# v of the dilated heads made with tokens on partitions, two head pairs per product; q and k kept in token order

## The chip, the cores and the metric

The kernel runs on one core of one Trainium2 chip. The metric is the device time of one execution in microseconds; smaller is better.

## The reference

Two layers of a hybrid encoder trunk over 512 tokens of 1024 channels in float32, then a last RMSNorm. Every layer makes all branch inputs and gates with one projection. Cut to what matters here:

```python
def dilated_attention(q, k, v):                 # patterns (128, 1), (512, 4), (2048, 16); blocks of 128 queries
    ...
        for off in offsets:
            idx = pos[:, None] + off[None, :]
            s = jnp.einsum('bhqd,bhqnd->bhqn', q_blk, jnp.take(kt, clip(idx), axis=2)) * scale
            lse = jax.nn.logsumexp(jnp.where(valid, s, NEG_INF), axis=-1, keepdims=True)
            outs.append(jnp.einsum('bhqn,bhqnd->bhqd', jnp.exp(s - lse), v_sel))
        wts = jax.nn.softmax(jnp.stack(lses, axis=0), axis=0)
        return jnp.sum(wts * jnp.stack(outs, axis=0), axis=0)

def hybrid_layer(x, ...):
    h = rms_norm(x, g)
    z = h @ w_in                                # 1024 -> 3712 columns
    aq, ak, av, ag, bq, bk, bv, bg, ca, cb, cg = jnp.split(z, splits, axis=-1)
    ya = neighbourhood_attention(aq, ak, av, rpb) * silu(ag)            # 4 heads of 64
    yb = dilated_attention(rotary(bq), rotary(bk), bv) * silu(bg)       # 6 heads of 64
    yc = conformer_conv(ca, cb, ...) * silu(cg)                         # 384 channels, 31 taps
    return x + concatenate([ya, yb, yc]) @ w_out
```

## The kernel before

**Layout.** x lies transposed: channels on partitions, in 8 blocks of 128, and the 512 tokens along the free dimension. The projection is cut into 29 input tiles of 128 output channels (`IN_TILES`), followed in each layer by 3 pointwise tiles of the convolution and 8 tiles of `w_out`; c counts these 40 tiles. Products are made in three parts: each operand is split into a high and a low f32r part, and `products` (line 611) issues hi·hi, lo·hi and hi·lo for each of the 8 blocks, 24 products of 128x128 by 512 columns to a tile. The weights are stationary and the activations move, so an output tile has channels on partitions and tokens along the free dimension.

**Weights.** Five slots (`SPL`), tile c in slot c % 5. The first 9 tiles of a layer (`PRE`) are read by SP and split by ScalarE and VectorE. Of every later tile, Pool loads the high part with a cast as soon as tile c - 5 is done (`load_hi`, line 1081), ScalarE writes its negative into the low slot, and Pool adds the full weights to it by an accumulating DMA (`load_lo`). Pool runs these in one queue with the second half of the rotary product (`rotate`, line 1118).

**Order.** After the 9 first tiles every layer runs through slots n = 0 to 42. In slot n TensorE does one half of input tile 9 + n // 2, then score products for the next units every fourth slot (`scores`, line 713), the transposes of the probabilities of unit n - 2 (`turn`, line 753) and, in slots 10, 18 and 26, the value products of a dilated pair (`values`, line 769, with the far blocks in line 787 and the near ones in line 792). VectorE puts in each slot the maxima, reciprocals, emptying of the tiles (`empty_tile`, line 1222), gates and two to four taps of the depthwise convolution (line 1318).

**Dilated heads.** Heads go in pairs (128 channels). A unit is one head and one block of 128 queries. Its 384 score columns are 256 near keys, and 128 far keys of the query's class (token number modulo 4). q, k and v of dilated pairs are stored by class, `(r a)` with r the class and token 4a + r: VectorE permutes them while it empties the tile (`scaled_by_class`, line 1217, with the norm's factors in class order in `rstd_c`). The near keys are then 4 x 32 columns, twice.

**v.** TensorE needs v with tokens on partitions. VectorE scales the tile into `vT`, transposes it in blocks of 32x32 (line 1257, and line 1259 for blocks shifted by half a block), SP stores the result to HBM in four pieces (`store_v`, line 505) and loads it back in eight (`load_v`, line 511: `v` for near and `v_far` for far blocks, lines 519 and 521). SP runs its queue in order: among other things it holds the swaps of rotary halves (`swap`, line 498), which wait for their tile. v of pair g is stored in slots 4, 12 and 16 and loaded in slots 5, 13 and 17.

Of the kernel before, what the change touches and what calls it, by code (L numbers as in the profile page):

```python
# [56 lines left out]
N_IN = len(IN_TILES)  # L57
PRE = 9
# [8 lines left out]
assert N_CH % SPL == 0  # L67

# [26 lines left out]
NEAR_LO = [min(max(P * b - REACH, 0), SEQ - NEAR) // CLASSES for b in range(QT)]  # L95
# [48 lines left out]
def build(nc, xT, w_in, w_pw, w_out, prm, gfin, nabias, lncnt, rope, out):  # L144
    with ExitStack() as ctx:
# [21 lines left out]
        v = sb("v", [P, 2, 4, NA_BLOCKS * BLK])  # L167
        v_far = sb("v_far", [P, 2, 4, CLASSES * BLK])
        vs = sb("vs", [P, SEQ + CLASSES * NA_BLOCKS * BLK])
        vT, vB = vs[:, 0:SEQ], vs[:, SEQ:]  # L170

        v_way = nc.dram_tensor("v_way", (DEPTH, PAIRS, BLK, P // BLK, CLASSES * NA_BLOCKS * BLK), F32, kind="Internal").ap()
# [17 lines left out]
        rstd_c = sb("rstd_c", [P, SEQ])  # L190
# [77 lines left out]
        dve_own = sem("dve_own")  # L268
        v_blocks = sem("v_blocks")
        v_stored = sem("v_stored")  # L270
# [81 lines left out]

        def bank_of(c):

            return sc[c % 2] if c in (2, 3) else acc[c % 2]
# [37 lines left out]
        V_STORED = 16 * QUADS  # L393

        def v_moves(g):

            return 2 * QUADS if g < DPAIRS else QUADS
# [5 lines left out]
        V_STORES = {4: 0, 12: 1, 16: 2, 23: 3, 31: 4}  # L403
        V_LOADS = {5: 0, 13: 1, 17: 2, 24: 3, 36: 4}
# [11 lines left out]
        def by_chunk(t):  # L416

            return t.rearrange("p (r m t) -> p r m t", r=CLASSES, t=BLK)

        def v_columns(g):  # L420

            return CLASSES * NA_BLOCKS * BLK if g < DPAIRS else SEQ

        def by_class(t):

            return t.rearrange("p (r a) -> p r a", r=CLASSES)

# [4 lines left out]
        def near_block(b, half):  # L432

            first, odd = divmod(NEAR_LO[b] + PCLS * half, PCLS)
            return first + (QT if odd else 0)
# [10 lines left out]
        def p_turned(q):  # L446

            return vs[:, 0:2 * SEQ] if q == 2 else (prob[:, 2:4, :], sq, None, zc)[q][:, :, :].rearrange("p r t -> p (r t)")
# [28 lines left out]
        def _(sp):  # L477
# [27 lines left out]
            def store_v(l, g):  # L505
                sp.wait_ge(v_blocks, PAIRS * l + g + 1)
                for i in range(QUADS):
                    n = v_columns(g)
                    sp.dma_start(v_way[l, g, :, i, 0:n], vB[BLK * i:BLK * (i + 1), 0:n]).then_inc(v_stored, 16)

            def load_v(l, g):
                sp.wait_ge(v_stored, V_STORED * (PAIRS * l + g + 1))
                if PAIRS * l + g >= 2:
                    sp.wait_ge(pv_done, PAIRS * l + max(g - 1, 0))
                for j in range(QUADS):
                    to = v[BLK * j:BLK * (j + 1), g % 2]
                    if g < DPAIRS:
                        t = v_way[l, g].rearrange("p i (r c) -> r p i c", r=CLASSES)[j]
                        sp.dma_start(to[:, :, :], t).then_inc(v_moved[g % 2], 16)
                        t = v_way[l, g].rearrange("p i (r m c) -> m p (i r) c", r=CLASSES, c=BLK)[j]  # L520
                        sp.dma_start(v_far[BLK * j:BLK * (j + 1), g % 2].rearrange("p i (r c) -> p (i r) c", r=CLASSES), t)\
                            .then_inc(v_moved[g % 2], 16)
                    else:
# [41 lines left out]
            for l in range(DEPTH):  # L565
# [4 lines left out]
                for n in range(UNITS):  # L570
                    c, ends = tile_at(n)
                    if ends and (r := rope_of(c)) is not None:
                        swap(l, r)
# [308 lines left out]
        def _(act):  # L882
# [119 lines left out]
            for l in range(DEPTH):  # L1002
# [22 lines left out]
                for n in range(SLOTS):  # L1025
# [4 lines left out]
                    if 0 < n <= UNITS:  # L1030
                        norm(l, n - 1)
# [650 lines left out]
```

## Time and profile before

| | us |
|---|---|
| median of 2 runs (lowest, highest) | 520.72 (518.14, 523.31) |
| the profiled execution | 523.56 |
| its span, first to last instruction | 521.8 |
| TensorE busy / VectorE / ScalarE / Pool | 504.3 / 363.3 / 244.7 / 164.7 |
| granted TensorE clock, mean | 0.993 |

Rows name a line, an engine (PE is TensorE, PEld its loads of stationary operands, DVE VectorE, ACT ScalarE, POOL GpSimd, SPq the DMA queue of SP), the tile written and the tiles read. Durations of TensorE's products overlap, as they are pipelined: what one costs is the distance between starts.

### The profile page before, as it was taken

The numbers are of one execution on the slowest core, as the hardware profiler recorded it, in microseconds if no ns is written. First come the engines' busy times: TensorE is split into PE (matmuls) and PEld (weight loads), VectorE is DVE, ScalarE is ACT, GpSimd is POOL, SyncE is SP. The second block draws the span as 40 slices with busy tenths as digits, with TensorE's granted clock in tenths as the row PEclk, the third lists the DMA queues.
The fourth block names the chain that finished last, engine by engine and source line by source line (L and its number), as shares of the span: only waits on it lengthen the run. The fifth ranks groups of instructions, "written<-read, shape, count | busy, mean of one in ns | idle before, by whom it ended". The sixth has DMA issues, their size and how long they took to land.

```text
span 521.8 us, 10087 instructions
## 1 busy us (share of the span) xinstructions
PE 504.3 (97%) x3902; PEld 405.7 (78%) x3902; DVE 363.3 (70%) x741; ACT 244.7 (47%) x483; POOL 164.7 (32%) x224
## 2 busy tenths in 40 slices
PE   8999999599999999999999999999999999999995
PEld 7888777487877777778888888778778787778883
DVE  6979787769995486621457978777999757752415
ACT  6712256346465575522543123655455555752224
POOL 0114233122123656533421223332111445663201
PEclk9999999899999999999999999999999999999998
DMA  8725679929998698999613277896799789899973
GB/s 287 301 71 131 157 182 264 213 68 222 227 212 223 144 265 185 239 219 304 149 41 101 62 181 176 198 210 137 197 253 235 179 204 264 217 226 224 225 184 161
DMA packets 57423, 100.93 MB, mean 193 GB/s; under 512 B 20640, under 2 KB 34464, under 8 KB 57376
## 3 DMA queue, kind: packets, MB, share of 16 engines
q0 software_dynamic: 19648, 62.93, 52.8%
q1 hardware_dynamic: 37440, 37.17, 24.9%
q8 instruction: 31, 0.51, 0.4%
q10 hardware_dynamic: 288, 0.19, 0.2%
q14 instruction: 16, 0.13, 0.1%
HBM read 84.92 MB, written 5.90 MB: 174 GB/s over the span
## 4 chain that ended last, share of the span: by engine, by line
PE 72%; DMA 10%; DVE 9%; issue 3%; SPq 3%; POOL 2%; ACT 1%; POOLq 0%; DVEq 0%; ACTq 0%
PE acc L619 17%; PE acc L620 16%; PE acc L621 16%; DMA sq<-sq 4%; PE sc L728 4%; DMA w_lo<-w_out 3%; PE tp L761 3%; DMA w_hi<-w_in 2%; DVE ub L1318 2%; DVE y L1318 2%; PE misc L792 2%; PE sc L681 1%; SPq L503 1%; PE sc L682 1%; PE sc L683 1%
## 5 line engine op out<-in xcount | busy, mean ns | idle before, releaser
L619 PE MATMUL acc<-act_hi,w_hi 128*128 128x512 f32 x480 | 194.3, 405 | 0.7 <-DMA w_lo<-w_out 0.7
L620 PE MATMUL acc<-act_hi,w_lo 128*128 128x512 f32 x480 | 187.6, 391 | 0.0
L621 PE MATMUL acc<-act_lo,w_hi 128*128 128x512 f32 x480 | 187.2, 390 | 0.0
L619 PEld LDWEIGHTS acc<-act_hi,w_hi 128*128 128x128 f32 x480 | 90.2, 188 | 22.4 <-issue 3.9
L621 PEld LDWEIGHTS acc<-act_lo,w_hi 128*128 128x128 f32 x480 | 90.2, 188 | 19.8
L620 PEld LDWEIGHTS acc<-act_hi,w_lo 128*128 128x128 f32 x480 | 90.3, 188 | 17.1 <-issue 0.5
L887 ACT ACTIVATE w_lo<-w_hi 128x1024 fp32r<-128x1024 f32 (+1 forms) x62 | 62.1, 1001 | 67.0 <-DMA w_hi<-w_out 39.9
L1318 DVE SCALAR_TENSOR_TENSOR y<-ub,par,y 128x512 f32<-128x512 f32 x90 | 68.7, 763 | 0.0
L1090 POOL DMA_DIRECT2D w_lo<-w_in x40 | 36.0, 900 | 100.0 <-ACT w_lo L887 99.4
L949 ACT ACTIVATE prob<-prob,nmx 128x384 f32<-128x384 f32 (+1 forms) x80 | 45.3, 566 | 46.7 <-DVE nmx L1340 46.7
L1318 DVE SCALAR_TENSOR_TENSOR ub<-ub,par 128x512 f32<-128x512 f32 x84 | 63.6, 757 | 0.0
L954 ACT ACTIVATE prob<-prob,rden 128x384 f32<-128x384 f32 (+1 forms) x80 | 45.0, 564 | 29.9 <-DVE rden L1356 29.9
L1118 POOL TENSOR_TENSOR sq<-sq,cs 128x512 f32<-128x512 f32 x12 | 17.4, 1449 | 76.2 <-DMA sq<-sq 76.2
L962 ACT ACTIVATE pT<-tp 128x384 f32<-128x384 f32 x48 | 23.1, 480 | 31.1 <-PE tp L761 30.8
L1085 POOL DMA_DIRECT2D w_hi<-w_in x40 | 25.7, 642 | 30.8 <-PE acc L621 30.8
L1340 DVE CUSTOM_DVE_ANT_0 prob<-sc,cnt 128x384 f32<-128x384 f32 x48 | 25.2, 552 | 9.8 <-PE tp L761 5.2
L728 PE MATMUL sc<-k,q 64*32 64x256 f32 (+1 forms) x1024 | 27.8, 341 | 0.0
L1090 POOL DMA_DIRECT2D w_lo<-w_out x16 | 14.2, 889 | 40.5 <-ACT w_lo L887 34.4
L761 PE MATMUL tp<-ident,prob 128*128 128x128 f32 x144 | 24.4, 279 | 2.3 <-ACT pT L962 2.1
L728 PEld LDWEIGHTS sc<-k,q 64*32 64x32 f32 x1024 | 18.0, 106 | 9.8 <-issue 7.1
L761 PEld LDWEIGHTS tp<-ident,prob 128*128 128x128 f32 x144 | 17.1, 140 | 10.8 <-issue 7.0
L1411 DVE TENSOR_TENSOR w_lo<-pT,w_hi 128x1024 fp32r<-128x1024 f32 (+3 forms) x23 | 23.1, 1022 | 2.7 <-ACT w_hi L896 1.5
(149 smaller groups left out, 707.5 us busy)
## 6 DMA issues: line engine op xcount, KB each, us to landing
w_hi<-w_in POOLq DMA_DIRECT2D x40, 512.0 KB, 6.6
w_lo<-w_in POOLq DMA_DIRECT2D x40, 512.0 KB, 7.0
w_hi<-w_out POOLq DMA_DIRECT2D x16, 512.0 KB, 6.8
w_lo<-w_out POOLq DMA_DIRECT2D x16, 512.0 KB, 7.3
pT<-w_in SPq DMA_DIRECT2D x15, 512.0 KB, 3.6
v<-v_way SPq DMA_DIRECT2D x40, 112.0 KB, 5.3
sq<-sq SPq DMA_DIRECT2D x48, 64.0 KB, 4.0
v_way<-vs SPq DMA_DIRECT2D x24, 112.0 KB, 5.2
```

What stands on the lines that cost most here:

```text
L619: nc.tensor.matmul(to[:, :], w_hi[:, slot, k, :], a_hi[:, k, :], start=i == 0, stop=False)
L620: nc.tensor.matmul(to[:, :], w_lo[:, slot, k, :], a_hi[:, k, :], start=False, stop=False)
L621: last = nc.tensor.matmul(to[:, :], w_hi[:, slot, k, :], a_lo[:, k, :], start=False, stop=i == K - 1)
L728: return nc.tensor.matmul(sc[2 * (b % 2) + h][rows, first:end], queries[own, g % 2, b * P + BLK * r:b * P + BLK * (r + 1)], keys_of(keys[o ...
L761: last = nc.tensor.transpose(tp[:, i * P:(i + 1) * P], prob[:, n % PROBS, i * P:(i + 1) * P], ident[:, :])
L887: nc.scalar.activation(w_lo[:, c % SPL, 0:K, :], w_hi[:, c % SPL, 0:K, :].bitcast(F32), ACT.Copy, scale=-1.0).then_inc(neg_ready, 1)
L949: nc.scalar.activation(p_of(n), p_of(n), ACT.Exp, scale=-1.0, bias=nmx[:, n % 4:n % 4 + 1], accum_out=den[:, n % 4:n % 4 + 1]).then_inc(e_ ...
L954: nc.scalar.activation(p_of(n), p_of(n), ACT.Copy, scale=rden[:, n % 4:n % 4 + 1]).then_inc(p_ready, 1)
L1085: pool.dma_start(w_hi[:, c % SPL, 0:K, :], src).then_inc(whi_in[c % SPL], 16)
L1090: pool.dma_start(w_lo[:, c % SPL, 0:K, :], src, accum_op=ALU.add).then_inc(wlo_in[c % SPL], 16)
L1318: ins = nc.vector.scalar_tensor_tensor(out=dst, in0=src, scalar=w, in1=dst, op0=ALU.mult, op1=ALU.add)
L1340: nc.vector.tensor_tensor_reduce(out=p_of(n), in0=sc[n % 4][:, 0:w], in1=add, scale=-1.0, scalar=3e38, op0=ALU.add, op1=ALU.min, accum_out ...
```

## The change

1. **v of dilated pairs.** In the tiles `("bv", j)` the activations are now the stationary operand, one block of 128 tokens at a time, and the weights move. Pairs 0 and 1 form a group (`V_GROUPS`): their weight tiles lie in neighbouring slots, and a product has 256 columns. Tiles 9 and 10 each hold two of the four token blocks of both pairs. Pair 2 is alone: tile 16 holds four token blocks of 128 columns. To have the group's tiles side by side, ("ca", 2) and ("bv", 1) change places, 9 and 14.
2. **Emptying.** VectorE scales a token block with the norm's factor of each partition, straight into `v`. The scaling by class and the transposes fall away for dilated pairs.
3. **Shifted and far blocks.** The two near blocks shifted by 64 tokens are made by ScalarE, with two copies across halves of the partitions (`mix`). The far blocks, which gather the tokens of a class, are made by one store to HBM and one load. Stores of pairs 0 and 1 go in slot 4, loads in 4, 8 and 18.
4. **Token order.** q and k of dilated pairs stay in token order. Query blocks and far keys are read with a step of 4 elements, near keys in one or two contiguous runs (`NEAR_RUNS`); `rstd_c` goes.
5. **Slots.** Tile c now lies in slot (c + 1) % 5, and the load that follows a tile of a group waits until the group's last tile is done.

```diff
 IN_TILES = [("cb", 0), ("bq", 0), ("ca", 0), ("bk", 0), ("cb", 1), ("ca", 1), ("bq", 1), ("cb", 2), ("bk", 1),
-            ("ca", 2), ("bv", 0), ("bq", 2), ("bg", 0),
-            ("bk", 2), ("bv", 1), ("bg", 1), ("bv", 2),
+            ("bv", 0), ("bv", 1), ("bq", 2), ("bg", 0),
+            ("bk", 2), ("ca", 2), ("bg", 1), ("bv", 2),
             ("aq", 0), ("ak", 0), ("av", 0), ("bg", 2),
             ("aq", 1), ("ak", 1), ("av", 1), ("ag", 0),
             ("ag", 1), ("cg", 0), ("cg", 1), ("cg", 2)]
 PART_AT = {"aq": 0, "ak": 256, "av": 512, "ag": 768, "bq": 1024, "bk": 1408, "bv": 1792, "bg": 2176,
            "ca": 2560, "cb": 2944, "cg": 3328}
...
+def slot_of(c):
+    return (c + 1) % SPL
...
 DKEY = NEAR + P
-NEAR_LO = [min(max(P * b - REACH, 0), SEQ - NEAR) // CLASSES for b in range(QT)]
+NEAR_BLOCKS = [(0, 1), (1, QT), (2, QT + 1), (2, 3)]
+NEAR_RUNS = [[(0, 0, NEAR)], [(0, P, P + REACH), (P + REACH, REACH, REACH)],
+             [(0, 2 * P, P + REACH), (P + REACH, P + REACH, REACH)], [(0, 2 * P, NEAR)]]
+V_FAR = QT + 2
 assert BLK == PCLS and all(d == 1 or d % CLASSES == 0 for _, d in PATTERNS)
...
+        def chunks_in(c):
+            gs = group_of(c)
+            n = QT // len(gs)
+            first = n * (c - first_tile(gs))
+            return range(first, first + n)
         def bank_of(c):
...
-                sp.wait_ge(v_blocks, PAIRS * l + g + 1)
-                for i in range(QUADS):
-                    n = v_columns(g)
-                    sp.dma_start(v_way[l, g, :, i, 0:n], vB[BLK * i:BLK * (i + 1), 0:n]).then_inc(v_stored, 16)
+                if g < DPAIRS:
+                    sp.wait_ge(acc_free, rows_there(l, g))
+                    to = v_way[l, g].rearrange("(c p f) -> p c f", c=QT, p=P)
+                    sp.dma_start(to, v[:, g % 2, 0:QT, :]).then_inc(v_stored[g % 2], 16)
...
+                sp.wait_ge(v_stored[g % 2], stored(l, g))
+                if g < DPAIRS:
+                    t = v_way[l, g].rearrange("(a r f) -> a r f", r=CLASSES, f=P)
+                    sp.dma_start(v[:, g % 2, V_FAR:, :], t).then_inc(v_moved[g % 2], 16)
+                    return
...
+            def v_products(l, c, half):
+                gs, base, chunks = group_of(c), slot_of(first_tile(group_of(c))), chunks_in(c)
+                width = P * len(gs)
+                mine = chunks[half * len(chunks) // 2:(half + 1) * len(chunks) // 2]
+                def weights(w, k):
+                    return w[:, base:base + len(gs), k, :]
+                for m in mine:
+                    at = width * (m - chunks[0])
+                    to, rows = bank_of(c)[:, at:at + width], slice(m * P, (m + 1) * P)
+                    for i, k in enumerate(X_ORDER[l]):
+                        nc.tensor.matmul(to, act_hi[:, k, rows], weights(w_hi, k), start=m == chunks[0] and i == 0,
+                                         stop=False)
+                        nc.tensor.matmul(to, act_lo[:, k, rows], weights(w_hi, k), start=False, stop=False)
+                    if m == 0:
+                        for t in range(len(gs)):
+                            pe.wait_ge(wlo_in[(first_tile(gs) + t) % SPL], landed(l, first_tile(gs) + t))
+                    for i, k in enumerate(X_ORDER[l]):
+                        last = nc.tensor.matmul(to, act_hi[:, k, rows], weights(w_lo, k), start=False,
+                                                stop=m == chunks[-1] and i == KD - 1)
+                if half:
+                    last.then_inc(tile_done, 1)
             def in_tile(l, c, first=0, end=KD, ready=None):
+                if (gs := group_of(c)) is not None:
+                    if c == first_tile(gs) and first == 0:
+                        for t in range(len(gs)):
+                            pe.wait_ge(whi_in[(c + t) % SPL], landed(l, c + t))
+                    if first == 0:
+                        pe.wait_ge(acc_free, emptied(l, c - 2))
+                    v_products(l, c, first // (KD // 2))
+                    return
                 if first == 0:
                     open_tile(l, c)
...
                     return nc.tensor.matmul(sc[2 * (b % 2) + h][rows, first:end],
-                                            queries[own, g % 2, b * P + BLK * r:b * P + BLK * (r + 1)],
+                                            in_order(q)[:, r] if g < DPAIRS else q[:, rows],
                                             keys_of(keys[own, g % 2, :]), start=True, stop=True)
                 for b in range(b, b + 2):
                     if g < DPAIRS:
-                        def near(t):
-                            t = t.rearrange("p (r a) -> p r a", r=CLASSES)[:, :, NEAR_LO[b]:NEAR_LO[b] + 2 * PCLS]
-                            return t.rearrange("p r (u a) -> p u r a", u=2)
+                        for at, first, width in NEAR_RUNS[b]:
+                            for r in range(CLASSES):
+                                for h in range(2):
+                                    product(b, r, h, at, at + width, lambda t: t[:, first:first + width])
                         for r in range(CLASSES):
                             for h in range(2):
-                                product(b, r, h, 0, NEAR, near)
-                        for r in range(CLASSES):
-                            for h in range(2):
-                                last = product(b, r, h, NEAR, DKEY, lambda t: t[:, P * r:P * (r + 1)])
+                                last = product(b, r, h, NEAR, DKEY, lambda t: in_order(t)[:, r])
                                 if r == CLASSES - 1:
                                     last.then_inc(s_ready, 1)
...
                                      accum_out=den[:, n % 4:n % 4 + 1]).then_inc(e_ready, 1)
+            def mix(l, g):
+                act.wait_ge(acc_free, rows_there(l, g))
+                for rows, first in ((slice(P // 2, P), 0), (slice(0, P // 2), 2)):
+                    ins = nc.scalar.activation(v[rows, g % 2, QT:V_FAR, :], v[rows, g % 2, first:first + 2, :], ACT.Copy)
+                ins.then_inc(v_mixed, 1)
             def norm(l, n):
...
                 if N_CH * l + c >= SPL:
-                    pool.wait_ge(tile_done, N_CH * l + c - SPL + 1)
-                pool.dma_start(w_hi[:, c % SPL, 0:K, :], src).then_inc(whi_in[c % SPL], 16)
+                    pool.wait_ge(tile_done, N_CH * l + last_use(c - SPL) + 1)
+                pool.dma_start(w_hi[:, slot_of(c), 0:K, :], src).then_inc(whi_in[c % SPL], 16)
...
                 dve.wait_ge(misc_ready, MISC_L * l + MISC_BC + 1)
-                nc.vector.tensor_copy(rstd[:, :], misc[:, :])
-                nc.vector.tensor_copy(by_class(rstd_c[:, :]), in_order(misc[:, :])).then_inc(misc_free, 1)
+                nc.vector.tensor_copy(rstd[:, :], misc[:, :]).then_inc(misc_free, 1)
...
-                return nc.vector.scalar_tensor_tensor(out=by_class(dst), in0=in_order(bank_of(c)[:, :]), scalar=factor,
-                                                      in1=by_class(rstd_c[:, :]), op0=ALU.mult, op1=ALU.mult)
+            def empty_rows(l, c):
+                gs, chunks = group_of(c), chunks_in(c)
+                if c == first_tile(gs) and PAIRS * l + gs[-1] >= 2:
+                    dve.wait_ge(pv_done, PAIRS * l + max(gs[-1] - 1, 0))
+                width, buf = P * len(gs), slice(gs[0] % 2, gs[0] % 2 + len(gs))
+                for m in chunks:
+                    at = width * (m - chunks[0])
+                    ins = nc.vector.tensor_scalar(v[:, buf, m, :],
+                                                  bank_of(c)[:, at:at + width].rearrange("p (g f) -> p g f", g=len(gs)),
+                                                  rcol[:, m:m + 1], None, ALU.mult)
+                    if m == chunks[-1]:
+                        ins.then_inc(acc_free, 1)
             def empty_tile(l, c):
...
                     nc.vector.tensor_tensor(zc[:, int(is_k), :], zs, cs[:, 0, :], ALU.mult).then_inc(dve_own, 1)
                     own[0] += 1
...
-                if r % 2:
-                    ins = nc.vector.tensor_tensor(keys[:, r // 2 % 2, :], z, zsw, ALU.add)
-                else:
-                    def by_tile(a):
-                        return a.rearrange("p (r b a) -> p b r a", b=QT, r=CLASSES)
-                    to = queries[:, r // 2 % 2, :].rearrange("p (b r a) -> p b r a", b=QT, r=CLASSES)
-                    ins = nc.vector.tensor_tensor(to, by_tile(z), by_tile(zsw), ALU.add)
-                ins.then_inc(qk_ready, 1)
+                to = (keys if r % 2 else queries)[:, r // 2 % 2, :]
+                nc.vector.tensor_tensor(to, z, zsw, ALU.add).then_inc(qk_ready, 1)
             def turn_blocks(half):
```

## Rows read from the trace of the kernel before

**Rows 1.** Page: busy us (share) and instructions by engine; chain that ended last.

```profile
span 521.8 us, 10087 instructions
...
PE 504.3 (97%) x3902; PEld 405.7 (78%) x3902; DVE 363.3 (70%) x741; ACT 244.7 (47%) x483; POOL 164.7 (32%) x224
...
PE 72%; DMA 10%; DVE 9%; issue 3%; SPq 3%; POOL 2%; ACT 1%; POOLq 0%; DVEq 0%; ACTq 0%
```

**Rows 2.** Groups by line and form, TensorE: count | busy us, mean ns | idle before.

```profile
L620 PE MATMUL acc<-act_hi,w_lo 128*128 128x512 f32 x480 | 187.6, 391 | 0.0
```

**Rows 3.** Timeline of TensorE (start us, us): starts 120 products apart.

```profile
231.07 0.39 PE L619 MATMUL acc<-act_hi,w_hi 128*128 128x512 f32 x1
...
258.27 0.39 PE L619 MATMUL acc<-act_hi,w_hi 128*128 128x512 f32 x1
```

**Rows 4.** Timeline of TensorE, layer 0; window with busy times, PEclk, DMA share, GB/s.

```profile
96.23 0.39 PE L621 MATMUL acc<-act_lo,w_hi 128*128 128x512 f32 x1
101.89 1.94 PE L787 MATMUL misc<-pT,v_far 128*32 128x128 f32 x32 [5.28 <-issue]
...
106.13 0.55 PE L761 MATMUL tp<-ident,prob 128*128 128x128 f32 x3
...
101.90:105.30 3.40, 3.40 (x72) 3.40 (x76) 0.00 (x0) 0.00 (x0) 0.01 (x1) 0.55 0.74 151
```

**Rows 5.** Timeline of the queue of SP; landings of L521 in that stretch.

```profile
76.76 1.88 SPq L509 DMA_DIRECT2D v_way<-vs  x4
81.78 2.94 SPq L503 DMA_DIRECT2D sq<-sq  x4
...
91.57 0.60 SPq L521 DMA_DIRECT2D v_far<-v_way  x1
...
DMA to landing us min/median/max: 5.4/6.0/10.2
```

**Rows 6.** Timeline of TensorE: value products of pair 1, layer 0.

```profile
134.41 1.08 PE L787 MATMUL misc<-pT,v_far 128*32 128x128 f32 x32
135.30 1.93 PE L792 MATMUL misc<-pT,v 128*32 128x128 f32 x64
137.16 0.55 PE L761 MATMUL tp<-ident,prob 128*128 128x128 f32 x3
```

**Rows 7.** Loads of stationary operands: timeline in the norm sums; group by form.

```profile
23.04 0.86 PEld L700 LDWEIGHTS misc<-ones,ssq 128*128 128x128 f32 x7
...
L620 PEld LDWEIGHTS acc<-act_hi,w_lo 128*128 128x128 f32 x480 | 90.3, 188 | 17.1 <-issue 0.5
```

**Rows 8.** Timeline of TensorE after tile 10; waits (us in total, times, longest).

```profile
70.17 1.58 PE L728 MATMUL sc<-k,q 64*32 64x256 f32 x64
...
PE tp L761 <- ACT pT L962: 2.1, 3, 1.3
```

**Rows 9.** Pool issues w_lo of tile 10; landings from 44 to 60; tile 9 starts.

```profile
48.96 1.05 POOL L1090 DMA_DIRECT2D w_lo<-w_in  x1
...
DMA to landing us min/median/max: 5.3/7.4/9.5
...
58.69 0.50 PE L619 MATMUL acc<-act_hi,w_hi 128*128 128x512 f32 x1
```

**Rows 10.** Groups by form, VectorE.

```profile
L1206 DVE SCALAR_TENSOR_TENSOR y<-acc,rstd 128x512 f32<-128x512 f32 x20 | 13.6, 680 | 0.6 <-PE acc L621 0.6
...
L1257 DVE STREAM_TRANSPOSE vs<-vs 128x512 f32<-128x512 f32 x6 | 4.3, 711 | 0.2
...
L1219 DVE SCALAR_TENSOR_TENSOR vs<-acc,rstd_c 128x512 f32<-128x512 f32 x6 | 4.1, 679 | 0.0
...
L1259 DVE STREAM_TRANSPOSE vs<-vs 128x384 f32<-128x384 f32 x6 | 3.2, 535 | 0.0
```

**Rows 11.** Timeline of TensorE: scores of two blocks, neighbourhood attention.

```profile
154.47 1.09 PE L728 MATMUL sc<-k,q 64*32 64x256 f32 x32
```

More of the change, by code:

```diff
@@ L57 @@
 N_IN = len(IN_TILES)
+V_GROUPS = [(0, 1), (2,)]
 PRE = 9
@@ L268, in build @@
         dve_own = sem("dve_own")
+        v_mixed = sem("v_mixed")
         v_blocks = sem("v_blocks")
-        v_stored = sem("v_stored")
+        v_stored = [sem(f"v_stored{i}") for i in range(2)]
         v_moved = [sem(f"v_moved{i}") for i in range(2)]
@@ L351, in x_tile, with group_of, first_tile, last_use @@
             return emptied(l - 1, N_IN + CT + k)
+        def group_of(c):
+            if c >= N_IN or IN_TILES[c][0] != "bv":
+                return None
+            return next(gs for gs in V_GROUPS if IN_TILES[c][1] in gs)
+        def first_tile(gs):
+            return IN_TILES.index(("bv", gs[0]))
+        def last_use(c):
+            gs = group_of(c) if c >= 0 else None
+            return c if gs is None else first_tile(gs) + len(gs) - 1
+        def chunks_in(c):
[3 more added lines that the diff above has]
+            return range(first, first + n)
         def bank_of(c):
@@ L391, in build, with stored, rows_there @@
         QUADS = P // BLK
-        V_STORED = 16 * QUADS
         def v_moves(g):
-            return 2 * QUADS if g < DPAIRS else QUADS
+            return 1 if g < DPAIRS else QUADS
+        def stored(l, g):
+            return 16 * sum(1 for m in range(l + 1) for p in range(PAIRS) if p % 2 == g % 2 and (m, p) <= (l, g))
+        def rows_there(l, g):
+            return emptied(l, IN_TILES.index(("bv", next(gs for gs in V_GROUPS if g in gs)[-1])))
         def v_landed(l, g):
@@ L414, in build, with blocks @@
         X_MOVED = 16 * QUADS * QUADS
[L416 to L426, printed above, removed]
         def in_order(t):
             return t.rearrange("p (a r) -> p r a", r=CLASSES)
-        def near_block(b, half):
-            first, odd = divmod(NEAR_LO[b] + PCLS * half, PCLS)
-            return first + (QT if odd else 0)
+        def blocks(g):
+            return v[:, g % 2].rearrange("p m f -> p (m f)")[:, 0:QUADS * NA_BLOCKS * BLK].rearrange("p (i c) -> p i c",
+                                                                                                   i=QUADS)
         def na_block(b, half):
@@ L573, in _ @@
                         swap(l, r)
+                    for g in V_STORES.get(n, ()):
+                        store_v(l, g)
+                    if n in V_LOADS:
+                        load_v(l, V_LOADS[n])
                     if BIAS_AT <= n < BIAS_AT + BIAS_RING:
@@ L765, in v_of @@
             def v_of(g, i, block):
-                return v[:, g % 2, i, BLK * block:BLK * (block + 1)]
+                if g < DPAIRS:
+                    return v[:, g % 2, block, BLK * i:BLK * (i + 1)]
+                return blocks(g)[:, i, BLK * block:BLK * (block + 1)]
             def values(l, g):
@@ L1089, in load_lo @@
                 pool.wait_ge(neg_ready, nth(l, c))
[L1090 removed]
+                pool.dma_start(w_lo[:, slot_of(c), 0:K, :], src, accum_op=ALU.add).then_inc(wlo_in[c % SPL], 16)
             def hi_next(l, c):
@@ L1349, in turn_p @@
                 if u == 0 and q == 2:
-                    dve.wait_ge(v_stored, V_STORED * PAIRS * (l + 1))
+                    for p in range(DPAIRS, PAIRS):
+                        dve.wait_ge(v_stored[p % 2], stored(l, p))
                 to = p_turned(q).rearrange("p (j u h t) -> p u h j t", j=QUADS, u=BATCH, t=BLK)[:, u]
@@ L1410, in weights_lo @@
                 m = nth(l, c) - 1
-                return nc.vector.tensor_tensor(w_lo[:, c % SPL, first:end, :], raw[:, m % RAW, first:end, :],
-                                               w_hi[:, c % SPL, first:end, :], ALU.subtract)
+                return nc.vector.tensor_tensor(w_lo[:, slot_of(c), first:end, :], raw[:, m % RAW, first:end, :],
+                                               w_hi[:, slot_of(c), first:end, :], ALU.subtract)
             def split_weights(l, c):
@@ L1608, in dil_table @@
         query = CLASSES * (PCLS * b + a) + r
-        near = [CLASSES * (NEAR_LO[b] + PCLS * half + a) + r for half in range(2)]
+        near = [np.arange(first, first + width) for _, first, width in NEAR_RUNS[b]]
         key = np.broadcast_to(np.concatenate(near), (P, NEAR))
```

102 lines of the change are left out of this document (44 added, 58 removed).

## The prediction

> **What bounds the kernel now.** I first read the page's busy shares and the chain that ended last: TensorE is busy for 97% of the span of 521.8 us and holds 72% of the chain; VectorE is busy for 70% and holds 9%, ScalarE holds 1% [rows 1]. The reader should see that work taken from another engine gives time only where TensorE waits for it. Next I read TensorE by line [rows 2]. Nearly all of it is the three f32r products for each weight block (hi·hi, hi·lo, lo·hi), 512 columns wide. Their 390 ns are a latency; what a product costs is the distance from one start to the next. Between 231.07 and 258.27 lie five tiles of 24 products without a pause, so a product costs 27.20/120 = 0.227 us, and a tile 5.45 us [rows 3]. Last I looked for TensorE's pauses. The largest is in layer 0: a product starts at 96.23, the next work, L787, the value product of pair 0, at 101.89 [rows 4]. The pause is 101.89 - 96.23 - 0.23 = 5.43 us. The profile names no engine for it, but the last v_far load was issued at 91.57, and the slowest of the four took 10.2 us to land: 101.8 [rows 5]. After it the granted clock is 0.55 for 3.4 us, and the value products take from 101.89 to 106.13, 4.24 us, where those of pair 1 take 134.41 to 137.16, 2.75 us [rows 4, 6]. The stall costs 5.43 + 1.49 = 6.9 us.
>
> **The change, part by part.**
> *Two pairs per product.* v of pairs 0 and 1 was 2 x 24 products of 512 columns, 10.9 us a layer. Now the activations are stationary, one of four blocks of 128 tokens, and the weights of two pairs move: 4 x 24 = 96 products of 256 columns. The columns in all are the same; the loads of a stationary block double. No row shows an f32r product under 512 columns, so I bound its cost from two sides. The array: the 213 ns that 512 columns take at 2.4 GHz halve to 107, and the 14 ns that a product has over that stay, 121 ns. The load: in the norm sums (L700), products of one column stand behind loads of 128x128 which take 192 ns each, as the f32r ones take 188; seven of them span 0.86 us, so they start (0.86 - 0.19)/6 = 0.112 us apart [rows 7]. Loads can thus overlap down to 112 ns, and 121 ns is the larger. Were a load's 188 ns exposed, it would be 188. I take 121, since L700 is the same load back to back: 96 x 0.121 = 11.6 us, +0.7 a layer, +1.4 in all (bounds -0.3 with 112, +14.3 with 188).
>
> *Pair 2 alone.* Its 96 products have 128 columns. Array time halves again, but the load stays, so they go at its pace: 96 x 0.112 = 10.8 against 5.45 us, +5.3 a layer, +10.6 in all. The upper bound is the fp32 form: L792 is 128 columns wide and leaves two records a product (x64 for 32), and each four of them side by side take (137.16 - 135.30)/16 = 0.116 us [rows 6]. An f32r product run as two such records with a load each would cost 2 x 112 = 224 ns, 21.5 us a layer. I take 112, because each f32r product has one record (x480 is 60 tiles of 8 blocks) [rows 2].
> The Trainium skill ("TensorE: Matmul & The Clock Gate", Back-to-back issue gap) puts a stream of loads and products at about 81 ns for 128 columns and 131 for 512. By its 81 this term would be an estimated +4.7 instead of +10.6. The trace has 227 where it says 131, so the measured row decides.
>
> *v's way through HBM.* Before, in layer 0, four stores went out at 76.76, then the queue of SP waited for tile 11 (the swap at 81.78), then came eight loads, the last at 91.57 [rows 5]. Now v leaves PSUM with tokens on partitions already; near blocks need no transfer, far blocks one store and one load. Tile 10, which holds half of the group's v, ends where the score products start, 70.17 [rows 8]. VectorE empties it some 2 us later, so the store is issued near 72; with 6 us for each of the two transfers, as the old loads had (10.2 at worst), the load lands near 85, at worst 93 [rows 5], and the products ask at 96.5. The stall goes, and its cold clock with it: -6.9. Behind the load's wait on SP is the swap of tile 11, which could not start before 81.8 anyway.
> *Waits for weights.* Tile 9 now needs tile 10's weights too. Pool issued w_lo of tile 10 at 48.96, and the slowest of that stretch took 9.5 us: 58.5. Tile 9 starts at 58.69 and asks for the low half 16 products later [rows 9]. Tile 14's load waits for tile 10 instead of 9, 5.45 us later, with three tiles still ahead of its use (16 us and the scores, against two transfers of 7.4 in the median) [rows 9]. Both cost nothing; without that cover each microsecond late is one on TensorE.
>
> *VectorE.* For each dilated pair it loses a scaling of 0.68 us and two transposes of 0.71 and 0.54, and in each layer a copy like a scaling: 3 x 1.93 + 0.68 = 6.5 us. It gains four scalings of 256 columns, 0.4 us each as estimated from 0.68 for 512, and four of 128 columns, 0.25: 2.6. Net -3.9 us a layer [rows 10]. Scalings of q and k cost the same in token order (680 against 679 ns). This is on the path only where TensorE waits for the softmax chain: 2.1 us in three waits, of which the 1.3 in layer 0 hang on a weight transfer [rows 8]. I take back the other 0.8: -0.8 (bounds 0 and -2.1).
> *ScalarE* gets two short copies for each pair; with 1% of the chain it hides them [rows 1].
> *Scores.* For two of four query blocks the near keys are two runs (192 and 64 columns), so 8 more products; the columns are the same, and only a second group's start is new, about 0.04 us: 12 groups, +0.5. Query blocks (stationary) and far keys (moving) are now read with a step of 4 elements, which no row shows on TensorE. VectorE reads PSUM with that step in L1219 as fast as without. So I take 0; the upper bound is the far part doubled: two query blocks take 1.58 us with far keys and 1.09 with the 256 near columns alone, 0.49 x 12 = +5.9 [rows 8, 11].
> The Trainium skill ("Advanced Engine Details and Errata", Memory Cachelines) says that reads which touch a 16-byte line only once are penalised. By that the time would end near this upper bound; no row shows it.
>
> **Sum.** 1.4 + 10.6 - 6.9 - 0.8 + 0.5 = +4.8 us. Against the profiled execution, 523.6 us (span 521.8 and 1.8 around it), that gives 528.4. The median of the two runs is 520.7, 2.9 below the profiled one. The stall hangs on one late landing and may be part of that spread, and it goes; so I carry only a small part of the difference down: **528 us**, +1.4% on the median. About 2% can be told from no change here, so "same" is 510.3 to 531.1.
>
> **Rivals.**
> *Likeliest* (0.59): loads set the pace at 128 columns, and the stall goes; 521 to 532.
> *The 128-column products run in the two-record form* (0.19), the slower side: 2 x 96 x 0.112 = +21.5, 550 us. For it: no row shows the narrow f32r form. Against it: one record a product. It decides from 0.112 + (531.1 - 528.4)/192 = 0.126 us a product on.
> *Strided reads cost* (0.13): 3 to 6 us more, and pair 2 perhaps at 121 ns (+1.7): 531 to 536. The VectorE row speaks against it.
> *Loads exposed* (0.05): 188 ns in both groups, +12.9 and +14.6: 556 us. L700 speaks against it.
> *Loads wholly hidden* (0.04), the faster side: 109 and 55 ns a product, -0.9 and -0.3 in place of +1.4 and +10.6: 515 us, 512 from the median. L700 speaks against it. With its floor even all waits gone give 523.6 - 0.3 + 10.6 - 6.9 - 2.1 = 524.9.
> *The v loads stay late* is a bound of the first: up to +6.9, if DMA queues are as full as they were.
>
> **How the numbers follow.** Slower by over 2%: 0.19 + 0.05, 0.09 of the strided case and 0.05 of the first one's upper edge, 0.38. Faster: 0.03, the low end of the last. Same: 0.59. From 520 to 552 the range holds all but the exposed loads, the hidden ones and some edges, about 0.18. The likeliest case's own range is 521 to 532.
>
> **What would show it.** In the changed kernel: starts 0.12 us apart in tiles 9 and 10 and 0.11 in tile 16, which then lasts 10.8 us with 96 records; no pause before the values of pair 0, no fall of the clock near 100 us; score blocks still 1.6 us; VectorE's busy time about 8 us lower. Starts 0.22 us apart in tile 16, or score blocks of 2 us, would prove a size wrong; a pause ahead of tile 9, a wait.

## The result, and the profile after

The changed kernel takes 534.2 us in the median of 11 runs (532.7 to 536.5), the kernel before 521.8 in 10 runs (516.9 to 526.0). The ratio is 1.026, with a 95% interval of 1.023 to 1.030: slower, by 12.4 us of medians. Forecast were 528 us and "same". The measured time lies in the stated range of 520 to 552, but the side was wrong, and that it lies inside is partly luck: the range reached that far for the two-record form, which did not occur. The profiled executions stand at 534.7 and 523.6 us, 11.1 apart. Some executions of a kernel take over 1.5% longer than its fastest; medians and ranges here hold all runs, ratios and intervals leave these slow ones out.

The page of the changed kernel, against [rows 1]:

```profile
span 532.9 us, 10876 instructions
...
PE 521.5 (98%) x4334; PEld 429.1 (81%) x4334; DVE 357.5 (67%) x737; ACT 249.2 (47%) x495; POOL 163.8 (31%) x224
...
PE 89%; DMA 6%; issue 1%; DVE 1%; ACT 1%; POOL 1%; SPq 1%; POOLq 0%; ACTq 0%; DVEq 0%
```

TensorE holds 89% of the chain, after 72%: the waits that the change was meant for are gone, and yet the end is later. So the time is in TensorE's own products. Its groups by line and form (count | busy us, mean ns | idle before), where [rows 2] had only 512 columns:

```profile
L642 PE MATMUL acc<-act_hi,w_lo 128*128 128x512 f32 x432 | 168.9, 391 | 0.0
L784 PE MATMUL sc<-k,q 64*32 64x128 f32 x384 | 19.1, 405 | 0.0
L784 PE MATMUL sc<-k,q 64*32 64x256 f32 x448 | 17.9, 387 | 0.0
L677 PE MATMUL acc<-w_hi,act_hi 128*128 128x256 f32 x64 | 16.0, 289 | 0.0
L677 PE MATMUL acc<-w_hi,act_hi 128*128 128x128 f32 x64 | 14.8, 277 | 0.0
L784 PE MATMUL sc<-k,q 64*32 64x192 f32 x192 | 6.8, 340 | 0.0
```

The narrow f32r products have one record each: x64 is 2 layers x 4 token blocks x 8 channel blocks. What they cost shows in the timeline of TensorE (start us, us), first tile 9, then tile 16:

```profile
66.08 0.28 PE L677 MATMUL acc<-w_hi,act_hi 128*128 128x256 f32 x1
...
66.80 0.28 PE L677 MATMUL acc<-w_hi,act_hi 128*128 128x256 f32 x1
```

```profile
114.45 0.27 PE L677 MATMUL acc<-w_hi,act_hi 128*128 128x128 f32 x1
...
115.12 0.27 PE L677 MATMUL acc<-w_hi,act_hi 128*128 128x128 f32 x1
```

Both pairs of rows lie six products apart: 0.72/6 = 0.120 us for 256 columns and 0.67/6 = 0.112 us for 128. The two terms of the forecast were 0.121 and 0.112.

The score products were forecast at 1.58 us for two query blocks, as in [rows 8]. Two query blocks of the changed kernel, later in layer 0, take 2.14 us from their start to that of the next work; "score blocks of 2 us" was the prediction's own sign of a wrong size:

```profile
86.24 2.21 PE L784 MATMUL sc<-k,q 64*32 64x256 f32 x80
88.38 0.55 PE L815 MATMUL tp<-ident,prob 128*128 128x128 f32 x3
```

To see how much that is in all, I added up the distances from each TensorE product's start to the next one's over both traces. The distance beyond 0.227, 0.120 or 0.112 us behind an f32r product is counted as waiting (changes of operand kind, about 0.1 us each, fall in it too).

| us, start to start | before | changed | forecast difference | difference |
|---|---|---|---|---|
| f32r products without waits | 414.7 | 426.4 | +12.0 | +11.7 |
| score products | 27.9 | 34.1 | +0.5 | +6.1 |
| waits behind f32r products | 22.3 | 16.6 | -5.4 (stall), -0.8 | -5.6 |
| value products | 25.6 | 24.1 | -1.5 (cold clock) | -1.5 |
| all, first to last product | 513.2 | 524.3 | +4.8 | +11.1 |

One row is off by 5.6 us, the scores. Its size shows in the far products of one query block, 16 records in both kernels: from the first of them (70.63 us in the kernel before, 86.72 in the changed one) to the first product of the next block it is 0.22 us before and 0.44 us now. The row of waits hides a second miss: the 5.4 us stall is gone, and so are the waits of the softmax chain in layer 1, but a new wait of 1.5 us has come up in layer 0. The queues of SP, VectorE and TensorE at that place, in that order:

```profile
76.43 1.61 SPq L533 DMA_DIRECT2D v_way<-v  x2
87.61 0.33 SPq L542 DMA_DIRECT2D v<-v_way  x1
87.99 2.88 SPq L527 DMA_DIRECT2D sq<-sq  x4
```

```profile
75.53 0.87 DVE L1291 TENSOR_SCALAR v<-acc,rcol 128x256 f32<-128x256 f32 x2
...
93.86 0.69 DVE L1353 TENSOR_TENSOR q<-zc,sq 128x512 f32<-128x512 f32 x1 [4.13 <-POOL sq L1185]
```

```profile
96.33 0.52 PE L815 MATMUL tp<-ident,prob 128*128 128x128 f32 x3 [1.54 <-ACT pT L1027]
```

The landings of the six such stores (L533) in this trace:

```profile
DMA to landing us min/median/max: 2.5/4.7/11.5
```

VectorE emptied tile 10 at 75.53, behind softmax steps in its queue, so the stores of v went out at 76.43, not near 72. The store of pair 0 took 11.2 us to land (that of pair 1 the 11.5), so its load was issued at 87.61. The swap of tile 11, at 81.78 in [rows 5], waits behind that load until 87.99. VectorE then stands 4.1 us for the rotary half, and TensorE 1.5 us for ScalarE. A second trace of the changed kernel (changed_again) has the same pattern: that store lands after 8.7 us, the swap goes out at 85.19, TensorE waits 1.9 us, and there the granted clock is 0.57 for the 3.6 us that follow, where the first trace has 1.00. Why the store takes so long is open: the share of DMA was 1.02 meanwhile, but it was 1.07 in layer 1, where the same store took 4.5 us.

### The profile page after: what moved, and what is told of

It reads as the page before. It is cut to its first block, busy times and chain, and to the rows that moved or that the text cites. A ratio compares the mean times of both kernels' runs of the same rounds, so it can differ in the third digit from the quotient of the medians.

```text
span 532.9 us, 10876 instructions
## 1 busy us (share of the span) xinstructions
PE 521.5 (98%) x4334; PEld 429.1 (81%) x4334; DVE 357.5 (67%) x737; ACT 249.2 (47%) x495; POOL 163.8 (31%) x224
## 4 chain that ended last, share of the span: by engine, by line
PE 89%; DMA 6%; issue 1%; DVE 1%; ACT 1%; POOL 1%; SPq 1%; POOLq 0%; ACTq 0%; DVEq 0%
PE acc L641 18%; PE acc L642 17%; PE acc L643 17%; PE sc L784 6%; PE tp L815 3%; PE acc L677 3%; DMA w_lo<-w_out 3%; PE acc L684 3%; PE acc L679 3%; DMA v_way<-v 2%; PE misc L850 2%; PE sc L736 1%; PE sc L641 1%; PE sc L643 1%; PE sc L737 1%; PE sc L642 1%
## 5 line engine op out<-in xcount | busy, mean ns | idle before, releaser
L641 PE MATMUL acc<-act_hi,w_hi 128*128 128x512 f32 x432 | 174.9, 405 | 0.7 <-DMA w_lo<-w_out 0.7
L642 PE MATMUL acc<-act_hi,w_lo 128*128 128x512 f32 x432 | 168.9, 391 | 0.0
L643 PE MATMUL acc<-act_lo,w_hi 128*128 128x512 f32 x432 | 168.4, 390 | 0.0
L641 PEld LDWEIGHTS acc<-act_hi,w_hi 128*128 128x128 f32 x432 | 81.2, 188 | 20.3 <-issue 3.5
L643 PEld LDWEIGHTS acc<-act_lo,w_hi 128*128 128x128 f32 x432 | 81.2, 188 | 17.9
L642 PEld LDWEIGHTS acc<-act_hi,w_lo 128*128 128x128 f32 x432 | 81.3, 188 | 15.5 <-issue 0.5
L1185 POOL TENSOR_TENSOR sq<-sq,cs 128x512 f32<-128x512 f32 x12 | 16.6, 1384 | 76.5 <-DMA sq<-sq 76.5
L784 PE MATMUL sc<-k,q 64*32 64x256 f32 (+3 forms) x1216 | 35.4, 359 | 0.0
L677 PE MATMUL acc<-w_hi,act_hi 128*128 128x128 f32 (+1 forms) x128 | 30.9, 283 | 0.0
L784 PEld LDWEIGHTS sc<-k,q 64*32 64x32 f32 x1216 | 24.3, 131 | 7.8 <-issue 5.7
L679 PE MATMUL acc<-w_hi,act_lo 128*128 128x128 f32 (+1 forms) x128 | 30.4, 279 | 0.0
```

The costliest lines, as they stand in the source:

```text
L641: nc.tensor.matmul(to[:, :], w_hi[:, slot, k, :], a_hi[:, k, :], start=i == 0, stop=False)
L642: nc.tensor.matmul(to[:, :], w_lo[:, slot, k, :], a_hi[:, k, :], start=False, stop=False)
L643: last = nc.tensor.matmul(to[:, :], w_hi[:, slot, k, :], a_lo[:, k, :], start=False, stop=i == K - 1)
L677: nc.tensor.matmul(to, act_hi[:, k, rows], weights(w_hi, k), start=m == chunks[0] and i == 0, stop=False)
L679: nc.tensor.matmul(to, act_lo[:, k, rows], weights(w_hi, k), start=False, stop=False)
L784: return nc.tensor.matmul(sc[2 * (b % 2) + h][rows, first:end], in_order(q)[:, r] if g < DPAIRS else q[:, rows], keys_of(keys[own, g % 2, ...
```

## Experiments

**What makes the score products long.** Three suspects: the moving operand's step (far keys), the stationary operand's step (queries), and the split near runs. One edit each, and one with two.

```diff
# far_dense
-  last = product(b, r, h, NEAR, DKEY, lambda t: in_order(t)[:, r])
+  last = product(b, r, h, NEAR, DKEY, lambda t: t[:, P * r:P * (r + 1)])
# query_dense: queries stored as "p (b r a)" by VectorE, then
-  in_order(q)[:, r] if g < DPAIRS else q[:, rows],
+  q[:, rows],
# both_dense: the two together
# one_run
+NEAR_RUNS = [[(0, 0, NEAR)], [(0, REACH, NEAR)], [(0, P + REACH, NEAR)], [(0, 2 * P, NEAR)]]
```

> The changed kernel with one edit: the far key products read 128 adjacent keys instead of every fourth one, so the far keys are the wrong ones, in the same number. The score products took 34.1 us start to start in the changed kernel against 27.9 before, +6.1. Theory A (the moving operand's step of 4 elements is what costs): the far products fall back by 4.8 us, the kernel to 529.4 us. Theory B (the stationary query blocks' step costs): no change, 534.2. Theory C (the split near runs cost): no change, 534.2.

> The changed kernel with queries again stored by block, class, token, as before the change, and read densely as stationary operand; keys as in the changed kernel. The result is the same function. Theory A (the moving step): no change, 534.2 us. Theory B (the stationary step): -5 to -6 us, 528 to 529. Theory C (split runs): no change.

> Both edits together: dense queries and dense (wrong) far keys. Theory A: as dense far keys alone, 529.4 us. Theory B: as dense queries alone, 528 to 529. If neither alone but both together bring it back, the two reads compete: 529 only here. Theory C: 534.2.

> The changed kernel with the near keys of each query block in a single run of 256 columns, so 8 products fewer in two of four blocks; the near columns then no longer match the order of v's blocks, so the output is another one. Theory C (splitting costs): -5 us or more, 529. Theories A and B: only the second group's start goes, -0.5 to -1.3 us, 533 to 533.7.

| kernel | us | score products, start to start |
|---|---|---|
| changed | 534.2 | 34.1 |
| far_dense | 529.6 (528.9 to 531.7) | 28.5 |
| query_dense | 535.1 (533.8 to 536.0) | 33.2 |
| both_dense | 530.9 (529.8 to 532.4) | 28.1 |
| one_run | 531.5 (530.9 to 532.5) | 32.0 |

Theory A holds: dense far keys alone give back 5.6 us of products and 4.6 us of time. The stationary step costs 0.4 to 0.9 us of products and nothing that can be seen in the time. Without the split, one_run has 2.0 us less of score products and 2.7 us less time, between the 0.5 to 1.3 us of theories A and B and the 5 of theory C. Part of that time is another thing: TensorE's wait for ScalarE is 0.4 us in its trace, against 1.5 in the changed kernel's (2.0 in far_dense, 2.2 in query_dense, 3.7 in both_dense, which fits that both_dense is no faster than far_dense). In both_dense the split is still there and the score products are back at 28.1, against 27.9 before. So the split costs next to nothing beside dense far keys: the two effects are not independent. The far products of the changed kernel by form are the second row of its groups above; in far_dense they are

```profile
L784 PE MATMUL sc<-k,q 64*32 64x128 f32 x384 | 13.4, 280 | 0.0
```

280 ns for one against 405, for the same 128 columns.

Since these runs and the first ones were on different chips, the main pair was run again side by side:

> The changed kernel itself, on the same chip as the others of this call: 533 to 536 us, as the anchor for the next one.

> The changed kernel with dense, wrong far keys, again, now beside the changed kernel on one chip. Theory A: 4.6 to 5.6 us below it. Rival: the 4.6 us found between two calls were a difference of chips, and they are equal here.

533.8 us (532.2 to 536.7) and 528.7 us (528.3 to 529.6): 5.1 us on one chip, with ranges that don't touch.

**The same read in the kernel before.** If the step costs by itself, it must cost there too.

> The kernel before with one edit: the far key products read every fourth key from the class-ordered keys instead of 128 adjacent ones, so the far keys are the wrong ones, in the same number. Theory A (the moving step of 4 elements costs in any kernel on TensorE's path): +4.8 us on the kernel before, as its removal gave 4.6 us in the changed kernel. Rival: the cost comes only with the other edits of the change: +0 to +1 us.

521.0 us (519.1 to 527.3) against 522.7 for the kernel before, ratio 1.000 (0.996 to 1.004), which is -2 to +2 us. Theory A's +4.8 is missing from the time. It is not missing from TensorE: the score products went from 27.9 to 32.1 us, to what one_run has with the same step and no split (32.0). The far ones by form, in the kernel before and then in this one:

```profile
L728 PE MATMUL sc<-k,q 64*32 64x128 f32 x384 | 10.8, 269 | 0.0
```

```profile
L728 PE MATMUL sc<-k,q 64*32 64x128 f32 x384 | 15.8, 394 | 0.0
```

So 4.2 us more work fitted in somewhere. This kernel's waits are shorter than those of the kernel before:

```profile
PE misc L787 <- issue: 1.3, 1, 1.3
...
PE tp L761 <- ACT pT L962: 0.6, 1, 0.6
```

There the pause ahead of L787 was 5.28 us [rows 4], the waits for ScalarE 2.1 [rows 8]. A second trace of the kernel before tells how steady that pause is.

> The kernel before itself, for a second trace. Theory H (the stall ahead of L787 is in every run): a pause of 5 to 6 us near 96 us with the clock at half behind it. Theory I (it hangs on how late one v_far load lands): a pause of another length, and a span that is shorter or longer by as much.

524.9 us. The waits of TensorE (us in total, times, longest), the landings of the v_far loads between 340 and 360 us, TensorE's timeline, and the window behind it (PE, PEld, DVE, ACT, POOL busy, PEclk, DMA share, GB/s):

```profile
PE misc L787 <- issue: 5.0, 1, 5.0
PE tp L761 <- ACT pT L962: 2.1, 1, 2.1
```

```profile
DMA to landing us min/median/max: 3.1/3.7/10.0
```

```profile
353.87 1.51 PE L787 MATMUL misc<-pT,v_far 128*32 128x128 f32 x24 [5.01 <-issue]
```

```profile
353.90:360.00 6.10, 6.10 (x103) 5.78 (x104) 1.06 (x2) 0.61 (x2) 1.27 (x1) 0.63 0.47 91
```

The stall is about as long as in the first trace but sits in layer 1, at 349 instead of 96 us, again with the clock at half behind it (0.50 in the first 3.5 us of that window). It ends as the last v_far load, issued at 343.75, has landed (10.0 us, 353.8). Neither theory holds as written: the pause is not near 96 as H has it, nor of another length as I has it. What is left of theory I is that it hangs on one late v_far load, and that which load is late differs between executions; in before_strided none is as late, and the pause is 1.3 us. To take its cause away, v's loads were replaced by loads of other data in long rows, and the strided read was put on top of that:

```diff
# before_light, in load_v for dilated pairs (v_far likewise, 512 columns of t)
-  sp.wait_ge(v_stored, V_STORED * (PAIRS * l + g + 1))
-  t = v_way[l, g].rearrange("p i (r c) -> r p i c", r=CLASSES)[j]
+  t = w_in[l, g][BLK * j:BLK * (j + 1)].rearrange("p k t -> p (k t)")
# before_light_strided: the same, and
+  last = product(b, r, h, NEAR, DKEY, lambda t: in_order(t)[:, r])
```

> The kernel before, with v and v_far of the dilated pairs loaded from the weights in rows of 2 to 3.5 KB, in the same slots and without waiting for v's store, in place of the 128-byte to 448-byte pieces of v's own way; so the values are wrong ones, and the stall ahead of L787 has no cause. Theory J (the kernel before carries a stall for late v loads in most runs, 5 to 7 us): 515 to 517 us. Rival: the stall is rare, 521 us.

> The last kernel with strided far keys. In the kernel before, the strided far keys made the score products 4.2 us longer and the time no longer (521.0 against 522.7 us). Theory J (the stall absorbed them): here, without the stall, +4 to +5 us on the last kernel. Rival K (the strided read costs TensorE's records, not its time): no change against the last kernel.

before_light takes 518.0 us (516.9 to 520.6), ratio 0.995 (0.992 to 0.999): in the median 2.9 us less than the kernel before, not 5 to 7. The edit also drops the wait for v's stores, so this is the worth of the late loads and of that wait together. before_light_strided takes 521.1 us (520.2 to 523.0), +3.1. That is less than the expected 4 to 5; from the 3.6 us by which its score products are longer (28.3 and 31.9 us start to start) the scatter of ten runs each can't tell it. The two profiled executions are only 0.5 us apart (spans 517.9 and 518.4), and their waits of TensorE show how, before_light first:

```profile
PE tp L761 <- ACT pT L962: 4.4, 6, 1.3
```

```profile
PE tp L761 <- ACT pT L962: 1.0, 2, 0.5
```

In this pair of executions the waits for the softmax chain shrink by 3.4 us while the score products grow by 3.6: where TensorE reaches a wait later, it waits less. In the medians most of the length reaches the time. So rival K falls: without v's late loads the strided read costs 3.1 us, with them nothing that can be seen. That the stall took it up, as theory J has it, fits both and isn't measured wait by wait. The changed kernel's trace has only one wait for ScalarE, of 1.5 us, and it is set by the late swap; there the same read costs nearly all it takes, 4.6 to 5.1 of 5.6 us.

**The swap behind the load.**

> The changed kernel with the load of pair 0's far blocks moved behind the swap of tile 11 in the queue of SP (slot 5 instead of 4). In the changed kernel's trace the swap starts at 87.99, right behind that load at 87.61, which waited for its store; VectorE then waits 4.1 us for the rotary half and TensorE 1.5 us at 96.33. Theory D (the load's wait holds the swap back): the swap goes out near 82, the wait at 96.33 is gone, -1.5 to -2 us, 532.5 us. Rival E (the DMA queues are full, the swap lands late all the same): no change, 534.2.

```profile
76.30 1.51 SPq L533 DMA_DIRECT2D v_way<-v  x2
81.69 2.43 SPq L527 DMA_DIRECT2D sq<-sq  x4
86.60 1.22 SPq L542 DMA_DIRECT2D v<-v_way  x2
```

The edit is `V_LOADS = {5: 0, ...}` instead of `{4: 0, ...}`. The swap went out at 81.69, the wait of the score chain for ScalarE is gone from TensorE's list, and the kernel took 532.8 us (532.4 to 532.9). The loads go out at 86.60, and the products don't wait for them. Theory D holds in the traces. In time it is 1.5 us below the changed kernel's 534.2, but 1.0 below its 533.8 on the same chip, with ranges that touch, so the size is known only roughly.

**A version without the two losses.** Pair 2's v is made as one 512-column tile again and turned by four TensorE transposes (its store and load move from slots 16 and 18 to 19 and 20); the far keys are read densely from a second copy of the keys in class order.

```diff
# keys_twice, with query_dense: in rotated, for k
+  to = keys_c[:, r // 2 % 2, :].rearrange("p (r a) -> p r a", r=CLASSES)
+  ins = nc.vector.tensor_tensor(to, in_order(z), in_order(zsw), ALU.add)
# turned_pair: V_GROUPS = [(0, 1)], and at the end of slot 17
+  last = nc.tensor.transpose(misc[:, m * P:(m + 1) * P], vT[:, m * P:(m + 1) * P], ident[:, :])
# then ScalarE, in slot 18
+  nc.scalar.activation(v[:, g % 2, 0:QT, :], misc[:, :].rearrange("p (m f) -> p m f", m=QT), ACT.Copy)
# all_three: both, and the load behind the swap
```

> The changed kernel with dense queries, and with the keys written a second time in class order by VectorE (6 more additions of 0.69 us), so that the far products read them densely; the same function is computed. Theory A (the moving step costs 4.8 to 5.6 us): the score products fall from 34.1 to about 28.1 us; VectorE's 4.1 us hide: 528.5 to 529.5 us. Rival: VectorE is late with it and TensorE waits as long: 531 or more.

> The changed kernel with pair 2's v made as a 512-column tile again (24 products), scaled by VectorE, turned by four TensorE transposes in PSUM and copied out by ScalarE. If the 96 products of 128 columns at 0.111 us are what pair 2 costs: -21.7 + 10.9 + 2 x 0.5 = -9.8 us, 524.4 us. If that product time were slack that other engines fill anyway: 530 or more.

> All three edits together. If the three costs are on TensorE's path and independent: 534.2 - 1.7 - 5.3 - 9.8 = 517.4 us, below the kernel before (521.8). If VectorE, which gets 5.5 us back, becomes late: 520 or more.

keys_twice took 530.5 us (527.3 to 533.2); its scores are at 28.3 us start to start, as expected, its median 1 us above the expected range and 0.5 below the rival's, and its four runs lie on both sides: they decide nothing. turned_pair took 527.9 us (526.0 to 529.8), 6.3 below the changed kernel instead of 9.8 (in its trace TensorE waits 1.2 us for the copy of v; the rest is open), and all_three 528.7 (524.9 to 529.8), far from 517.4. The waits of TensorE in all_three name a place:

```profile
PE misc L863 <- ACT v L1035: 6.1, 2, 3.1
```

and ScalarE's timeline shows what stood in front of that copy, the exponentials of slot 18, which wait for VectorE:

```profile
129.94 0.61 ACT L1027 ACTIVATE prob<-prob,nmx 128x384 f32<-128x384 f32 x1 [2.12 <-DVE nmx L1445]
...
131.06 0.57 ACT L1035 ACTIVATE v<-misc 128x512 f32<-128x512 f32 x1
```

TensorE turned v at 124.89, did half a tile of products, and then stood 3.1 us until 131.99: the value products of pair 1 write the PSUM tile `misc`, which held the turned v until ScalarE had copied it out. In the 3.4 us after 132.0 the granted clock is 0.57. So the copy was moved to the head of slot 18:

> The kernel with all three edits, and ScalarE's copy of pair 2's turned v moved to the head of slot 18, before the softmax steps that wait for VectorE. In the all-three run TensorE waited 3.3 us for that copy in each layer, and its clock fell after it. Theory F (only the copy's place in ScalarE's queue cost this): both waits and both clock falls go, -9 us, 519 to 520 us. Rival G (VectorE is late, with 5.5 us of work more): other waits of the same size come up, 526 us or more.

> As the last, without the second copy of the keys: strided far keys and queries as in the changed kernel, the load behind the swap, pair 2's v turned by TensorE with the early copy. If the terms are independent: 534.2 - 1.7 - 9.8 = 522.7 to 525 us; with the all-three-early run it gives the worth of dense score reads, 5 us.

all_three_early took 519.1 us (518.0 to 520.7, 12 runs), turned_early 523.7 (522.7 to 525.0). Theory F holds: 9.6 us between the two places of one copy of 0.57 us, both in the medians and in the spans of the traces (525.7 and 516.1), the mean granted clock is back from 0.990 to 0.999, and no wait for ScalarE is left. The two kernels ran on different chips; against the kernel before on the same chip each, the ratios are 1.013 and 0.997, some 8 us. The two runs of this last step, on one chip, give 4.6 us for dense score reads. all_three_early stands at 0.997 of the kernel before (0.995 to 0.999), a gain that the interval just separates from none, and 15.1 us below the changed kernel.

## Why the forecast was wrong

*Two pairs per product, +1.4, and pair 2 alone, +10.6*: right. The distances were 0.120 and 0.112 us, and the sum of the f32r products grew by 11.7 us. The pace of L700's loads, 0.112 us, is what 128 columns cost, so it was the right row to read. The two-record form did not occur. The 81 ns of the Trainium skill ("TensorE: Matmul & The Clock Gate", Back-to-back issue gap) did not either.

*v's way through HBM, -6.9*: right for the profiled execution (pause and cold clock are gone from the trace), too large for the median. before_light puts the late loads and the wait for the stores in the kernel before at 2.9 us in the median; I had seen that the stall might be part of the spread of two runs, and carried only a small part of it.

*The scores, +0.5 with the step taken as 0*: this is the step that failed. The step of 4 elements in the moving operand costs 4.2 us in the kernel before's products and 5.6 in the changed one's, where the split runs are beside it; I had this as the upper bound, +5.9, and as a rival at 0.13, whose 531 to 536 us hold the measured 534.2. I took 0 from the row of VectorE reading PSUM, another engine and another memory, which said nothing of TensorE's reads of SBUF. Here the trace agrees with the Trainium skill ("Advanced Engine Details and Errata", Memory Cachelines): reads that touch a 16-byte line once are penalised, 405 ns against 280 in the far products. The upper bound's mechanism, the far part doubled, was the right one (0.44 against 0.22 us a query block). Only the moving operand paid; the same step in the stationary one cost under 1 us, a difference that the page does not make.

*"Behind the load's wait on SP is the swap of tile 11, which could not start before 81.8 anyway"*: wrong by the store's issue and landing. I used 6 us, with 10.2 as the worst; it was issued 4 us later than I thought and took 11.2. The later issue could be read beforehand: in [rows 5] the old stores went out at 76.76, from the same place in VectorE's queue. The swap slipped by 6.2 us, and load_after_swap gave back 1.0 to 1.5 us.

*VectorE, -0.8*: right in kind. VectorE's busy time fell by 5.8 us (363.3 to 357.5), not 8; the scalings of v take 475 and 341 ns, not 400 and 250, which is 1.3 us of that. The softmax waits of layer 1 are gone; since TensorE also got longer, the two reasons can't be told apart.

With the scores at +6.1 and the swap at +1.5, the forecast sum of +4.8 would have been +11.9, against 11.1 measured between the profiles. Between the medians, 12.4 apart, the account stays open: with 2.9 us in place of 6.9 for v's way the same sum gives +15.9, and no run takes the other 3.5 apart.

## What to carry to other kernels

When an edit changes how an operand is read, price that read on the engine that does it; if no row shows it, the bound with a stated mechanism behind it weighs more than a row of another engine. Work added to TensorE is not worth its length but its length less the waits that it fills: the strided reads cost 5 us in the changed kernel, 3 in the kernel before without its late loads, and nothing that can be seen in the kernel before itself. And a wait put into an in-order queue is priced by the latest landing, with the next thing in that queue named: here a 256-KB store and a swap on SP, and in all_three a 0.57 us copy behind an exponential, which cost 8 to 10 us with the slow clock after it.

## What the runs showed of the hardware

An f32r product of 256 columns costs 0.120 us and one of 128 columns 0.112 us where each has its own 128x128 load: half the columns save 7%. That fits a floor set by the loads, which follow each other 0.112 us apart in the norm sums [rows 7]; widths between the two were not run. Far score products with a moving step of 16 bytes take 405 ns from start to end instead of 280, and adding a split of the near runs beside them costs 2.0 us more of products, while beside dense reads it costs nothing that can be seen. I have no explanation for the last. Kernels differ in the spread of their times: on one chip, 28 runs of the kernel before lay between 517.5 and 532.0 us, 12 of all_three_early between 518.0 and 520.7. Late loads of v have a part in it, as 10 runs of before_light, where v's loads wait for no store, lay between 516.9 and 520.6, beside 19 of the kernel before between 516.3 and 528.9.
